# A hybrid decoder step on one core: the 0/1 selection matrix as stationary operand, transposes ahead of the channel maps, the samples' state rows mixed one layer early, and the last expert weights in two halves

## The diff under test

Four parts:

1. `rows_of_first` makes `first` the stationary operand and the tile's rows the moving one, 512 columns at a time: two products per tile in place of eight. The result is rows instead of columns. ACT and DVE copy one half of it each to `first_rows`, and the new `turn_first` transposes it in eight steps. Layer 0 uses the PSUM banks 6, 7 for the rows and 0, 1 for the columns, layer 1 the other way round. On ACT the copy stands ahead of the exponentials (L1153), on DVE ahead of `members(4)`.
2. In layer 1 `turn_h(u - 1)` stands between `mix(u)` and `maps(u)` for u = 2, 3, 4, no longer behind `maps(u)`.
3. The product of the samples' state rows is made in layer 0, ahead of pair 15, into a free part of PSUM bank 7, and copied by DVE to `mix_before`. In layer 1 it is put into PSUM by two products with the identity (one per four blocks), to which the samples' own rows are added.
4. Pair 15's w1, w3 and w2 are written out in SP's code, and w2 comes as two DMAs, each with one half of the rows of both experts, on two semaphores. `results_by_half` runs over the rows on the outside and waits for the second half in the middle.

```diff
-        ROWS_BANK = (6, 0)
+        ROWS_BANK, COLUMNS_BANK = (6, 0), (0, 6)
...
-                return 32 * (3 * l + (3 * i + j) // 4 + 1)
+                return 32 * (3 * l + (3 * i + j) // 4 + 1) + 16 * l
...
-                with sp.Fori(TURNS + 1, PAIRS) as i:
+                with sp.Fori(TURNS + 1, PAIRS - 1) as i:
                     for j in range(3):
                         load(l, i, j, j, (j, PAIRS * l + i))
+                for j in range(2):
+                    load(l, PAIRS - 1, j, j, (j, PAIRS * (l + 1) - 1))
+                sp.wait_ge(y_done, PAIRS * (l + 1) - 1)
+                rows = pair_rows("moe_w2", l, PAIRS - 1)
+                for part, signal in ((slice(0, PIECE // 2), wt_in[2]), (slice(PIECE // 2, PIECE), wt_in[3])):
+                    sp.dma_start(ring[:, 4:6, part], rows[:, :, part]).then_inc(signal, 16)
...
+                act.wait_ge(rows_done, l + 1)
+                nc.scalar.activation(first_rows[:, 0:512], ps[:, ROWS_BANK[l], :], ACT.Copy).then_inc(rows_out, 1)
                 act.wait_ge(mem_ready, TILES * (l + 1))
                 nc.scalar.activation(dexp, dexp, ACT.Exp).then_inc(gexp_ready, 1)
...
                 first_members(TILES - 1)
-                for p in range(2, TILES):
-                    members(p)
+                members(2)
+                members(3)
+                dve.wait_ge(rows_done, l + 1)
+                V.tensor_copy(first_rows[:, 512:D], ps[:, ROWS_BANK[l] + 1, :]).then_inc(rows_out, 1)
+                members(4)
...
                 dve.wait_ge(mem_turned, 2 * l + 2)
+                if l == 0:
+                    V.tensor_copy(mix_before.rearrange("p k c -> p (k c)"), ps[:, 7, P:P + KC * NB])
                 V.tensor_copy(memT[:, SEQ:TOK], ps[:, 7, 0:NB]).then_inc(memT_ready, 1)
...
-                        T.matmul(out, prev[0:NB * KEEP, cols], poolstate[0:NB * KEEP, 0, g, :], start=True, stop=False)
-                        last = T.matmul(out, hall[0:NB, t, cols], poolstate[0:NB, 1, g, :], start=False, stop=True)
+                        if k % 4 == 0:
+                            T.matmul(ps[:, k // 4, :].rearrange("p (k c) -> p k c", k=4)[:, :, 0:NB], ident, mix_before[:, k:k + 4, :],
+                                     start=True, stop=False, skip_group_check=True)
+                        last = T.matmul(out, hall[0:NB, t, cols], poolstate[0:NB, 1, g, :], start=False, stop=True, skip_group_check=True)
...
+            def results_by_half(pieces, second_half_in):
+                mats = [w.rearrange("p (k d) -> p k d", k=FC) for w in pieces]
+                for k in range(FC):
+                    if k == FC // 2:
+                        pe.wait_ge(wt_in[3], second_half_in)
+                    for c in range(2):
+                        for half, w in enumerate(mats):
+                            r_ = slice(half * CAP, (half + 1) * CAP)
+                            last = T.matmul(ps[r_, 5 + c, :], hactT[:, k, r_], w[:, k, c * 512:(c + 1) * 512],
+                                            start=(k == 0), stop=(k == FC - 1))
+                return last
...
-                    for k in range(KC):
-                        last = T.matmul(ps[:, ROWS_BANK[l] + k // 4, (k % 4) * P:(k % 4 + 1) * P], hall[0:n, t, k:D:KC],
-                                        first[0:n, t].rearrange("p a c -> p (a c)"), start=(p == 0 and k % 4 == 0),
-                                        stop=(p == TILES - 1), skip_group_check=True)
-                    if p == TILES - 1:
-                        last.then_inc(x_turned, 1)
+                    for c in range(2):
+                        last = T.matmul(ps[:, ROWS_BANK[l] + c, :], first[0:n, t].rearrange("p a c -> p (a c)"),
+                                        hall[0:n, t, c * 512:(c + 1) * 512], start=(p == 0), stop=(p == TILES - 1))
+                    if p == TILES - 1:
+                        last.then_inc(rows_done, 1)
+
+                def turn_first():
+                    pe.wait_ge(rows_out, 2 * l + 2)
+                    for k in range(KC):
+                        last = T.transpose(ps[:, COLUMNS_BANK[l] + k // 4, (k % 4) * P:(k % 4 + 1) * P], first_rows[:, k:D:KC], ident)
+                    last.then_inc(x_turned, 1)
...
                         mix(u)
+                        if u >= 2:
+                            turn_h(u - 1)
                         maps(u)
-                        if u >= 1:
+                        if u == 1:
                             turn_h(u - 1)
...
                 rows_of_first(4)
+                turn_first()
                 for p in range(2, TILES):
                     slot_sums(p)
...
+                    if l == 0 and tiles[0] == NT:
+                        pe.wait_ge(pool_in, 16 * (4 + NG))
+                        for k in range(KC):
+                            T.matmul(ps[:, 7, P + k * NB:P + (k + 1) * NB], prev[0:NB * KEEP, k * P:(k + 1) * P], poolstate[0:NB * KEEP, 0, k // 2, :],
+                                     start=True, stop=True)
```

More of the change, by code:

```diff
@@ L276, in build @@
         first = at(26900, TILES, 2, CAP)
+        first_rows = at(14400, D)
         xslot = at(R + 1485, PAIRS).bitcast(U32)
@@ L308, in build @@
         mixT = at(24840, KC, P)
+        mix_before = at(26320, KC, NB)
         pscale = at(25864, D)
@@ L470, in build @@
         w1_used = sem("w1_used")
+        rows_done = sem("rows_done")
+        rows_out = sem("rows_out")
         xg_in = sem("xg_in")
@@ L1631, in columns @@
                         dve.wait_ge(h_done, PAIRS * l + i)
-                    b = ROWS_BANK[l] if at_first else 0
+                    b = COLUMNS_BANK[l] if at_first else 0
                     V.tensor_tensor(xgT, ps[:, b:b + 2, :].rearrange("p a (k c) -> p (a k) c", k=4),
@@ L2366, in pair @@
                         pe.wait_ge(y_out, PAIRS * l + i)
-                    results([weights(slots[2], half) for half in range(2)]).then_inc(y_done, 1)
+                    if last:
+                        results_by_half([weights(slots[2], half) for half in range(2)], 32 * 3 * (l + 1) + 16 * (l + 1)).then_inc(y_done, 1)
+                    else:
+                        results([weights(slots[2], half) for half in range(2)]).then_inc(y_done, 1)
                 def turn_members(tiles):
```

## What the kernel has to compute

```python
def pool_mixer(h, prev, pos0, w_groups, scale):      # layer 1
    ext = jnp.concatenate([prev, h], axis=1)         # prev: the last 15 pooling-input rows
    csum = cumulative sum of ext over tokens, with a zero row ahead
    for gi, w in enumerate((2, 4, 8, 16)):           # 4 groups of 256 channels
        win_sum = csum[t + 16] - csum[t + 16 - w]
        mixed = win_sum / min(w, pos + 1) - h[:, :, group gi]
        outs.append(mixed @ w_groups[gi])            # 256 x 256 map
    return concatenate(outs) * scale

def hier_moe(h, ...):                                # both layers
    glog = h @ wg_group + bg_group                   # 4 groups, the best one is taken
    elog = h @ wg_exp + bg_exp                       # its 8 experts, the best 2 are taken
    # every token goes to 2 of 32 experts, weighted by its gates
    y[token] += gate * ((silu(x @ w1[e]) * (x @ w3[e])) @ w2[e])
```

## Baseline

| | |
|---|---|
| time of the runs | 1523.56, 1520.02, 1522.69 us, median 1522.69 us |
| profiled execution | 1520.08 us, of which the span of instructions is 1518.3 us |
| PE busy | 1288.2 us (85%) |
| DVE, ACT, POOL busy | 362.3, 249.3, 83.0 us |
| HBM read, written | 479.75 MB, 36.56 MB |
| mean granted TensorE clock | 0.95 |
| layer 0: mixer and router | to 440.9 us |
| layer 0: 16 pairs | 440.9 to about 929 us |
| layer 1: mixer and router | to 1019.1 us |
| layer 1: 16 pairs and the end | to 1518.3 us |

### One profiled run, no edit

One profiled execution on the slowest core, in us unless ns is written; L12 is line 12 of the kernel. 1 busy time (PEld: TensorE's weight loads), 2 busy tenths in 40 slices (PEclk: granted clock), 3 DMA queues, 4 the chain that ended last, 5 costly groups with the idle time before them and its releaser, 6 DMA issues.

```text
span 1518.3 us, 14684 instructions
## 1 busy us (share of the span) xinstructions
PE 1288.2 (85%) x5936; PEld 649.5 (43%) x5936; DVE 362.3 (24%) x828; ACT 249.3 (16%) x442; POOL 83.0 (5%) x100
## 2 busy tenths in 40 slices
PE   6999989999999976777778879999978877888875
PEld 3678866644573322222232224874422322232222
DVE  2054477531441010110010005541100100010006
ACT  3233544332201000000000002420000000000002
POOL 1000000000000020000000000000100000000000
PEclk9999999999989988999999999889999999999998
DMA  9334556525169999999999998348999999999994
GB/s 349 86 88 155 180 152 213 139 85 236 69 272 413 427 403 416 426 429 425 428 426 426 424 428 352 144 161 364 427 427 428 426 427 427 428 426 426 426 420 182
DMA packets 73839, 492.95 MB, mean 325 GB/s; under 512 B 16797, under 2 KB 21565, under 8 KB 48694
## 3 DMA queue, kind: packets, MB, share of 16 engines
q1 hardware_dynamic: 57248, 449.35, 72.4%
q0 software_dynamic: 13536, 36.97, 7.3%
q10 hardware_dynamic: 3006, 5.97, 1.1%
HBM read 479.75 MB, written 36.56 MB: 340 GB/s over the span
## 4 chain that ended last, share of the span: by engine, by line
PE 52%; DMA 40%; DVE 3%; issue 2%; ACT 2%; SPq 0%; ACTq 0%; DVEq 0%
DMA ring<-in_moe_w 38%; PE ps L2179 19%; PE ps L1852 5%; PE ps L1859 5%; PE ps L2190 4%; PE ps L2111 3%; PE ps L2264 3%; PE ps L2168 1%; PE ps L2218 1%; DMA ring<-in_w_in 1%; PE ps L1901 1%; PE ps L2385 1%; PE ps L1882 1%; DVE arena L1321 1%; PE ps L2149 1%
## 5 line engine op out<-in xcount | busy, mean ns | idle before, releaser
L2179 PE MATMUL ps<-ring,arena 128*64 128x512 f32 x1920 | 465.9, 641 | 132.0 <-DMA ring<-in_moe_w 131.6
L2179 PEld LDWEIGHTS ps<-ring,arena 128*64 128x64 f32 x1920 | 149.1, 147 | 442.6 <-issue 265.3
L2190 PE MATMUL ps<-ring,arena 128*64 128x512 f32 x960 | 214.4, 598 | 30.2 <-issue 15.8
L1732 DVE TENSOR_TENSOR arena<-arena,ps 128x512 f32<-128x512 f32 x32 | 22.0, 688 | 788.6 <-ACT arena L1157 788.6
L2190 PEld LDWEIGHTS ps<-ring,arena 128*64 128x64 f32 x960 | 78.9, 138 | 144.9 <-issue 130.8
L1852 PE MATMUL ps<-arena,ring 128*128 128x260 f32 x512 | 121.4, 397 | 0.9 <-ACT arena L891 0.9
L1157 ACT ACTIVATE arena<-ps 128x512 f32<-128x512 f32 x32 | 19.1, 597 | 556.8 <-PE ps L2179 556.8
L1852 PEld LDWEIGHTS ps<-arena,ring 128*128 128x128 f32 x512 | 100.0, 198 | 18.8 <-issue 1.7
L1859 PE MATMUL ps<-ring,arena 128*128 128x512 f32 x192 | 87.8, 604 | 0.8 <-DMA ring<-in_w_in 0.8
L1163 ACT ACTIVATE arena<-ps,arena 128x1024 f32<-128x1024 f32 x32 | 35.6, 1113 | 317.6 <-PE ps L2190 317.6
L799 POOL DMA_INDIRECT arena<-hn_rows,arena x30 | 30.5, 1018 | 549.4 <-PE ps L2341 508.5
(11 more groups left out here) (302 smaller groups left out, 1030.1 us busy)
## 6 DMA issues: line engine op xcount, KB each, us to landing
ring<-in_moe_w SPq DMA_DIRECT2D x90, 4096.0 KB, 22.3
arena<-in_moe_w SPq DMA_DIRECT2D x12, 2048.0 KB, 18.5
ring<-in_w_in SPq DMA_DIRECT2D x7, 2048.0 KB, 19.7
y_rows<-c_zero POOLq DMA_DIRECT2D x2, 4160.0 KB, 17.9
ring<-y_rows SPq DMA_DIRECT2D x8, 1024.0 KB, 13.9
arena<-in_x_prompt SPq DMA_DIRECT2D x8, 512.0 KB, 6.6
ring<-in_w_out SPq DMA_DIRECT2D x2, 2048.0 KB, 12.7
hn_rows<-arena POOLq DMA_DIRECT2D x8, 512.0 KB, 6.2
```

The costliest lines, as they stand in the source:

```text
L2179: last = T.matmul(ps[r_, 2 + j, :], xgT[:, k, r_], w[:, k, :], start=(k == 0), stop=(k == KC - 1))
L2190: last = T.matmul(ps[r_, 5 + c, :], hactT[:, k, r_], w[:, k, c * 512:(c + 1) * 512], start=(k == 0), stop=(k == FC - 1))
```

## Expected

PE (52% of the path) and DMA (40%) alternate as the bound, so time saved between weight streams counts in full. Terms -8.0, -2.0, -5.0, -7.2 and 0 sum to -22.2, from 1522.69 to 1500.5 us; range 1490 to 1509.

## On the chip

Run time went down by 1.7%.

| | before | after |
|---|---|---|
| time, median (range, runs) | 1521.36 us (1519.52 to 1523.56, 4) | 1498.45 us (1496.15 to 1500.89, 4) |
| profiled execution | 1520.08 us, span 1518.3 | 1500.89 us, span 1499.1 |
| PE busy | 1288.2 us | 1278.8 us |
| layer 0, selection to first pair | 22.16 us | 14.67 us |
| layer 0, stream: first pair to last w3 product | 468.3 us | 469.5 us |

After against before is 0.983 of the time, with a 95% interval of 0.980 to 0.986: 22.9 us less. From here on "stream" is the time from the start of a layer's first pair to the start of its last w3 product.

The account below looks back on a forecast made before the run.

Parts of the forecast that it names:

- Case A: The forecast itself for the whole kernel: 1500.5 us, own range 1496 to 1504; chance 0.57.
- Selection, layer 0: Layer 0, selection to first pair: four 512-column passes a tile start the pair at 432.85, not 440.86; -8.0 us.
- the strided load set the old pace: Selection before the change: the strided weight load, not the columns or clock, paces passes at 0.245 us each.
- Transposes ahead of the maps: Layer 1 mixing steps, u = 2 and 3: ACT's copy runs under the maps; -2.0 us, bounds 0 to -2.2.
- The samples' step: Layer 1, samples' mix to end of logits: 20 small passes for 32, 16.98 us becomes 12.0; -5.0 us.
- Selection, layer 1: Layer 1, end of logits to first pair: 24.78 us before, -8.9 less 1.7 for one half-clock stretch; -7.2 us.
- Halves: Last w2 of each layer in two DMAs: w2 already lands before DVE's copy ends; 0, possibly -1.7.
- a stream's length is fixed by its bytes: Weight streams of both layers: length unchanged, so a us saved between streams counts in full, one inside counts nothing.
- D: Rival: the weight stream hides the gain and its restart does not move; 1522.7 us, chance 0.03.
- E: Rival, slower: PE stays at half clock through pairs 0 to 3, losing 15 us a pair; chance 0.03.
- B: Rival: all dense selection passes run at half clock in both layers; about 1512.5 us, chance 0.12.
- C: Rival: no half-clock stretch in layer 1, full clock in both layers' last w3 product; 1492 us, chance 0.25.

Follow-up runs that it names:

- before_packed: The kernel before, with the selection's channels taken as blocks of 128 neighbours in place of every eighth channel, so later values differ; 1509.78 us in one run.
- undo_order: The changed kernel with the router's transposes behind the maps again in layer 1; median 1507.15 us, ratio 0.989 to the kernel before.
- undo_samples: The changed kernel with the samples' state product made in layer 1 again; median 1502.49 us, ratio 0.985 to the kernel before.
- silu_fill: The changed kernel with a one-element Silu behind the router's exponentials and, in layer 1, two unused products around turn_first; median 1494.26 us, ratio 0.980 to before.

## Afterwards

### Why the prediction was right, step by step

It said 22.2 us less in sum, by -8.0, -2.0, -5.0, -7.2 and 0. The median moved by 22.9 and the profiled span by 19.2. Case A held, though not by every term:

- Selection, layer 0 (-8.0): -7.5. The missing 0.5 are small excesses of the tiles (0.2 and 0.1) and of `ranks` (0.2). The passes cost what the row of the 512-column projection said: 8 in 3.53 us at full clock (0.44 each, said 0.43), and 12 in 7.12, said 6.9. Copy 0.70 (0.69) and transposes 1.16 (1.15). The bound of +1.7 that I left out of this term was the clock falling in the sparse stretch ahead of the pair, at the cost of its products. These kept the full clock (7.09). It was the next sparse stretch, ahead of `results`, behind which the clock was down.
- That the strided load set the old pace: shown, by `before_packed`. The Trainium skill (TensorE: Matmul & The Clock Gate, section LDWEIGHTS) gives the load of a stationary operand as its number of columns over 1.2 in ns, 107 ns for 128 columns, and has no term there for how they lie in memory. The contiguous operand is near that (0.115 us a pass at full clock), the strided one took 0.240 to 0.245.
- Transposes ahead of the maps (-2.0): -2.25, each logits step right behind its maps.
- The samples' step (-5.0): -5.55. `mix` took 2.52, said 3.1, since a pass of 8 columns took 0.12 us, said 0.155. The maps were partly at half clock as assumed (4.71, said 5.24). The state product is hidden, as said.
- Selection, layer 1 (-7.2): -6.5, 18.24 us in place of 24.78. I expected `ranks` to wait for the last tile's membership, at 8.55 us. The wait is real: where the two tiles ahead of it run at full clock, it stands in the chain at 8.97 us (`undo_order`, `undo_samples`, `silu_fill`). In after the two tiles took 5.21 us, at part half clock, and covered it, and `ranks` came at 9.95. The price of the clock was mis-sized: I charged one stretch of 1.7. Against the terms of the sum, `ranks` came 1.4 late, the last two tiles took 0.3 more, the transposes 0.6 and the rest 0.1, together 2.4. The pair's product, counted at 8.7 as unchanged, took 8.98.
- Halves (0): 0, and also at full clock, the case that I had kept open for it.
- That a stream's length is fixed by its bytes: nearly. This is the statement that failed. The streams grew by 1.2 and 2.3 us. In layer 1 that goes with the first pair's w2 slot coming free late enough for the queue to run dry; in layer 0 the queue ran dry too, but the 1.2 lie within what streams differ by without it. Against that stands a full-clock w3 product at the very end of layer 1 (8.78 before, 7.09 after): from that product's start to `results` 11.78 became 10.09. This the sum did not have; I had it as a possible gain.

The profiled spans add up: -7.5 + 0.5 (the selection starts later, 419.19 against 418.70) + 1.2 - 14.3 + 2.3 - 1.7 = -19.5, measured -19.2; what follows the last `results` is 0.4 longer. The 3.7 us between the two measures of the gain are the distances of the two profiled executions from their medians, 1.3 and 2.4. What makes executions of one kernel differ was not tried. Across kernels the selection's start moved by up to 5 us (414.7 to 419.7) without any edit ahead of it. The four terms come to -21.8 in the trace, near the -22.2, and that is no luck; but what the sum left out gave back 2.3 of it, and that the medians still differ by 22.9 is.

Of the rivals, D falls (the restart moved with the pair) and E too (pairs 1 to 3 of layer 0 run at full clock). B and C both name the clock, and both happened in small: half clock in layer 1's tail and in `results`, full clock in the last w3 product of layer 1.

### What to carry to other kernels

Look at how the stationary operand of a small product lies in memory. Here a product with 128 moving columns took 0.24 us a pass with a strided stationary operand and 0.115 with a contiguous one, at full clock (32 in 7.68 and in 3.67). The cure is to swap the operands, or to store the stationary one contiguously. A gain ahead of a weight stream counts in full only if the first work of the stream frees its slots as early as before; look at the DMA's rate a few us behind the moved start. Take one-off costs such as an activation function's table load out of the step that frees the first slot, and see whether its products kept the full clock.

### What the hardware showed that I had not expected

- A strided load slows a product of 128 columns to 0.245 us a pass, but the eight transposes of `turn_first`, with the same stride of 8 elements in their operand, take 1.16 us, 0.145 each. Eight of `turn_h`, whose operand is contiguous, take 0.89 to 0.92.
- The strided load held its pace at half and at full clock (10 passes in 2 us at either); the same load from contiguous columns went from 11 to 20 passes in 2 us when the clock rose.
- Two unused products (1.05 and 0.86 us), one of them put into a wait, made the chain from the last selection product to the pair shorter than it was without them (3.63 against 4.16 us).
- ACT's first silu of a layer has 1.28 us of table load ahead of it; a one-element Silu behind the last exponential moves it off the path.
